# One layer pair of a retention / differential-attention encoder on one core: the retention norm's scaling moved from ScalarE to VectorE, and the feed-forward loop's order rewritten

## Chip, cores and metric

The kernel runs on one core of one Trainium2 chip. The metric is device time in microseconds (us), the median of several executions. Engines are named as the profile does: PE is TensorE (PEld its weight loads), DVE is VectorE, ACT is ScalarE, POOL is GpSimd, SP is SyncE.

## What is computed

Two layers, each on 544 rows of width 1024 (512 prompt rows and 32 rows of a running stream). All of it is in float32. A layer is a mixer and a convolutional GLU:

```python
def mixer_output(o_r, g_r, o_d, ga, gb, p, lam_init):
    ret = rmsnorm(o_r, p['ret_norm_g']).reshape(B, L, RET_V) * jax.nn.silu(g_r)
    dif = (rmsnorm(o_d, p['diff_norm_g']) * (1.0 - lam_init)).reshape(B, L, DIFF_W)
    y = jax.nn.sigmoid(ga) * (ret @ p['w_branch_a']) + jax.nn.sigmoid(gb) * (dif @ p['w_branch_b'])
    return y @ p['w_out']

def conv_glu(h, prev, p):
    u = h @ p['w_up']                                  # 1024 -> 2 * 2816
    pad = jnp.concatenate([prev, u], axis=1)
    c = p['conv_b'] + p['conv_w'][0] * pad[:, 0:L]     # three taps along the rows
    for j in range(1, CONV_W):
        c = c + p['conv_w'][j] * pad[:, j:j + L]
    a, g = jnp.split(c, 2, axis=-1)
    return (jax.nn.silu(g) * a) @ p['w_down'], pad[:, -(CONV_W - 1):]
```

`o_r` is the output of the retention branch (4 heads of 256), `o_d` that of the differential attention (8 heads of 128).

## The kernel before

Each engine has its own program, written out by hand; engines meet at semaphores only, and every engine runs its instructions strictly in the written order. A layer is a row of phases: S (input norm), D (four times: two attention heads), R (twice: two retention heads), M (gates, branch and output projections), F and G (the two halves of the feed-forward: 11 up units, then 8 down units each).

**Weights.** Every product is made of three matmuls (high x high, high x low, low x high parts). A weight unit of 128 x 2048 is loaded by SP into `raw` (two slots); ACT copies it, rounded, to `whi` in two halves (`hi`, L1007); POOL subtracts the halves to get the rest `wlo` (`lo`, L490), both of its inputs from SBUF, and raises `w_ready`. PE starts unit j after `w_ready` j. ACT's `hi` of unit j+1 waits for PE's end of unit j-1, which frees the slot.

**Retention, phase R.** Two heads per turn. At a head's end ACT squares the outputs into `ssr` (L1458), copies the state to `sout` (L1260) and issues two DMAs (L1265). DVE makes `msr` (L1806), POOL the power -0.5 in `rsr` (L539), DVE multiplies it by `rs1` (L1809), and ACT scales `oret` by it, five instructions (L1271). The next head's `hi` is behind that in ACT's order, and the next head's first bank evictions (L1234) behind the `hi`.

**Phase M.** 16 units of 4 tiles (t = 0..3), each tile 24 matmuls. Units 0 and 1 are gate projections; DVE evicts each tile with `raw_gate` (L1835, one input in PSUM), multiplies kept gates with `kept_gate` (L1840, both inputs in SBUF) and sums squares with `sums_of_dif` (L1817). Ahead of each tile of units 2 and 3 PE transposes a chunk of `oret` (`ret_chunk`, L669); the first of these waits, before, for ACT's work of the earlier phase alone. POOL's order is lo 1, lo 2, power dif0, power dif1, lo 3, ...

**Up loop of F and G.** Unit j gives four tiles: (s=1, half 0), (1, 1), (0, 0), (0, 1), s=1 being the gate g. DVE evicts each to `up` (`evict`, L1931, L1934, L1936; one input in PSUM). Each s then needs ACT's first tap (`first_tap`, L1364, out to `ca[:, s]`) and DVE's second and third (`taps`, two instructions of L1943, both tensor inputs in SBUF). ACT makes `th` by tanh (L1370), DVE `gated` (L1950) and `product` (L1957) give `af`, ACT rounds it to `act` (`gated_hi`, L1375), and DVE takes the rest (`product_lo`, L1963). Before, iteration j of DVE is

```python
evict(j, 1, 0); evict(j, 1, 1)
taps(j - 1, 0); product(j - 1)
taps(j, 1); product_lo(j - 1)
evict(j, 0, 0); gated(j); evict(j, 0, 1)
```

and of ACT `hi(j+1, 0)`, `hi(j+1, 1)`, `first_tap(j-1, 0)`, `last_rows(j-1)` (L1382), `state_rows(j+1)` (L1392), `first_tap(j, 1)`, `gated_hi(j-1)`, `half_tanh(j)`. PSUM banks alternate between even and odd units, so that PE may be up to a unit ahead of the evictions. After unit 10 the last product goes evict, first tap, taps, product, `gated_hi`, `product_lo`, and PE, which meanwhile has done all other parts of the first down tiles (60 matmuls), waits for it (L961).

Of the kernel before, what the change touches and what calls it, by code (L numbers as in the profile page):

```python
# [45 lines left out]
ALU = mybir.AluOpType  # L46
# [188 lines left out]
def program(nc, A, known):  # L235
# [4 lines left out]
    with ctx:  # L240
# [18 lines left out]
        msr = sb("msr", [P, TILES])  # L259
        rsr = sb("rsr", [P, TILES])  # L260
# [221 lines left out]
        def pool_program(S):  # L482
# [27 lines left out]
            with S.layers() as l:  # L510
# [23 lines left out]
                with S.body("R") as i:  # L534
                    for hh in range(2):
                        for j in range(3 * hh + 1, 3 * hh + 4):
                            lo("R", j)
                        e.wait_ge(*S.at("dve_step", ("ms", "ret", hh)))
                        e.tensor_tensor(rsr[:, :], msr[:, :], mhalf[:, 0:TILES], ALU.pow).then_inc(*S.up("pool_step", ("rstd", "ret", hh)))  # L539
                with S.body("M"):  # L540
                    lo("M", 1)
                    lo("M", 2)
                    power(20, "dif0", 0)
                    power(20, "dif1", 20)
                    for j in range(3, 17):
                        lo("M", j)
# [10 lines left out]
        def pe_program(S):  # L557
# [121 lines left out]
            with S.layers():  # L679
# [200 lines left out]
                with S.body("M"):  # L880
# [10 lines left out]
                    def ret_chunk(c):  # L891

                        if c == 0:
                            e.wait_ge(*S.at("act_step", k=0))
                        feature_transposes(lambda m: oret[0:ROWS[m], c, m, :], f"s{c % 2}", ("ret", c), 1, 1)
# [96 lines left out]
        def act_program(S):  # L992
# [69 lines left out]
            with S.layers() as l:  # L1062
# [137 lines left out]
                with S.body("R") as i:  # L1200
                    prev = None
                    t = 0
                    for hh in range(2):
# [63 lines left out]
                        e.wait_ge(*S.at("dve_step", ("rsr", hh)))  # L1267
                        for m in range(TILES):
                            r = ROWS[m]
                            v = oret[0:r, ds((i * 2 + hh) * 2, 2), m, :]  # L1270
                            e.activation(v, v, ACT.Copy, scale=rsr[0:r, m:m + 1]).then_inc(  # L1271
                                *S.up("act_step", key=("oret", hh) if m == NT else None))
# [76 lines left out]
                def feed_forward(phase):  # L1349
# [52 lines left out]
                    for j in range(FB):  # L1402
                        if j:
                            hi(phase, j + 1, 0)
                            hi(phase, j + 1, 1)
                            first_tap(j - 1, 0)
                            last_rows(j - 1)
                        if 0 < j < FB - 1:
                            state_rows(j + 1)
                        first_tap(j, 1)  # L1410
                        if j:
                            gated_hi(j - 1)
                        half_tanh(j)
# [48 lines left out]
        def dve_program(S):  # L1462
# [86 lines left out]
            with S.layers() as l:  # L1549
# [139 lines left out]
                with S.body("R") as i:  # L1689
                    for hh in range(2):  # L1690
# [68 lines left out]
                        def gated(ib):  # L1759
# [44 lines left out]
                        e.wait_ge(*S.at("act_free_t", ("os", hh)))  # L1804
                        e.wait_ge(*S.own())
                        e.tensor_scalar(msr[:, :], ssr[:, :, ds(head, 1)].rearrange("p m h -> p (m h)"), 1.0 / RET_DV, EPS,  # L1806
                                        ALU.mult, ALU.add).then_inc(*S.up("dve_step", key=("ms", "ret", hh)))
                        e.wait_ge(*S.at("pool_step", ("rstd", "ret", hh)))
                        e.tensor_tensor(rsr[:, :], rsr[:, :], rs1[:, :], ALU.mult).then_inc(*S.up("dve_step", key=("rsr", hh)))  # L1809
                with S.body("M"):  # L1810

                    e.wait_ge(*S.at("act_free_o", k=0))
                    e.wait_ge(*S.at("act_free_t", k=0))
                    def sums_of_dif(q):
                        e.wait_ge(*S.at("act_step", ("sqd", q)))
                        e.wait_ge(*S.own())
                        e.tensor_reduce(ss[:, q * 20:q * 20 + 20], squares_of_dif[:, :, :].rearrange("p m (h d) -> p (m h) d", h=4), AX, ALU.add).then_inc(  # L1817
                            *S.up("dve_step", key=("ssd", q)))
                        mean(20, HW, f"dif{q}", q * 20)
# [22 lines left out]

                    def ret_lo(c):
# [14 lines left out]
                    for t in range(4):  # L1858
                        raw_gate(1, t)
                        if t % 2:  # L1860
                            kept_gate(2 + t // 2)
                        if t == 2:
                            sums_of_dif(1)
# [55 lines left out]
                def feed_forward(phase):  # L1919
# [27 lines left out]
                    def gated(j):  # L1947
                        e.wait_ge(*S.at("act_step", ("th", j)))
                        e.wait_ge(*S.own())
                        e.scalar_tensor_tensor(out=th[:, :], in0=th[:, :], scalar=1.0, in1=ca[:, 1, :],  # L1950
                                               op0=ALU.add, op1=ALU.mult).then_inc(*S.up("dve_step"))

                    def product(j):
# [3 lines left out]
                        e.scalar_tensor_tensor(out=af[:, :], in0=th[:, :], scalar=0.5, in1=ca[:, 0, :],  # L1957
# [17 lines left out]
                    for j in range(FB):  # L1975
                        if j >= 2:
                            e.wait_ge(*S.at("act_step", ("cs", j - 2)))
                        evict(j, 1, 0)
                        evict(j, 1, 1)
                        if j:  # L1980
                            taps(j - 1, 0)
                            product(j - 1)
                        taps(j, 1)
                        if j:
                            product_lo(j - 1)
# [123 lines left out]
```

## Time and profile before

| | us |
|---|---|
| median of 3 runs | 2385.72 (2383.57 to 2388.49) |
| the profiled execution, its own time | 2388.49 |
| its span in the profile | 2386.6 |
| PE busy in the span | 2297.6 (96%) |
| DVE, ACT, POOL busy | 1131.4 (47%), 966.5 (40%), 851.3 (36%) |
| granted clock of PE, mean | 0.993 |

Matmuls are pipelined: one takes some 290 ns from start to end, but a new one starts about every 125 ns, so a busy PE row shows that none of the pauses was longer than that overlap. Busy shares of the other engines are low, but they work in chains that hand over from one to another.

### The profile page before, as it was taken

The page shows a single profiled execution, that of the slowest core. Times are in us where ns is not written, and L with a number is a line of the kernel's source. Part 1 is how long each engine was busy: PE and PEld are TensorE (multiplying, and loading weights), DVE is VectorE, ACT ScalarE, POOL GpSimd, SP SyncE. Part 2 cuts the span into 40 slices and gives each one's busy share as a digit, 9 for nine tenths or more (in the row PEclk, how much of TensorE's full clock was granted, in tenths as well). Part 3 has the DMA queues.
Part 4 walks back from the last instruction along what each step waited for, and adds up shares of the span by engine and source line. Part 5 has one row for each costly group of instructions (what it writes and reads, how often), then busy time and mean ns, then how long its engine had stood idle before and what let it go on. Part 6 is the DMA issues. An engine that isn't in the chain of part 4 may idle for free.

```text
span 2386.6 us, 50229 instructions
## 1 busy us (share of the span) xinstructions
PE 2297.6 (96%) x17560; PEld 2188.9 (92%) x17560; DVE 1131.4 (47%) x1918; ACT 966.5 (40%) x1829; POOL 851.3 (36%) x380
## 2 busy tenths in 40 slices
PE   5999999999999999999999999999999999999999
PEld 5788889889999999999988898798999999999999
DVE  3644453333545576156344644533345455742663
ACT  3544553333423343244335545533343234422443
POOL 3243232223433343343451342232333443434433
PEclk9999999999999999999999999999999999999999
DMA  4132212121222222322232122122122222223223
GB/s 150 51 102 70 85 60 68 60 90 60 89 72 89 83 88 70 108 89 73 80 99 72 63 83 85 51 83 86 60 72 75 72 89 89 84 75 101 90 67 105
DMA packets 81237, 193.28 MB, mean 81 GB/s; under 512 B 7232, under 2 KB 36000, under 8 KB 81056
## 3 DMA queue, kind: packets, MB, share of 16 engines
q1 hardware_dynamic: 59120, 172.38, 22.0%
q10 hardware_dynamic: 21936, 18.56, 2.4%
q8 instruction: 104, 1.70, 0.3%
q14 instruction: 77, 0.63, 0.1%
HBM read 177.50 MB, written 13.42 MB: 80 GB/s over the span
## 4 chain that ended last, share of the span: by engine, by line
issue 57%; PE 25%; POOL 14%; DVE 2%; ACT 1%; POOLq 0%; DVEq 0%; ACTq 0%
POOL wlo L490 11%; PE ps L602 6%; PE ps L604 6%; PE ps L603 6%; POOL rstd L496 3%; PE ps L961 2%; PE ps L962 2%; PE ps L963 2%; DVE ca L1943 1%; PE ps L641 0%; PE ps L642 0%; PE ps L643 0%; PE ps L669 0%; DVE af L1957 0%; DVE odif L1828 0%
## 5 line engine op out<-in xcount | busy, mean ns | idle before, releaser
L490 POOL TENSOR_TENSOR wlo<-raw,whi 128x1024 fp32r<-128x1024 f32 (+1 forms) x330 | 758.7, 2320 | 1338.4 <-ACT whi L1007 1338.4
L602 PE MATMUL ps<-hl,whi 128*128 128x272 f32 x2496 | 723.6, 290 | 2.4 <-DVE hl L1847 2.4
L604 PE MATMUL ps<-hl,wlo 128*128 128x272 f32 x2496 | 719.6, 288 | 0.0
L603 PE MATMUL ps<-hl,whi 128*128 128x272 f32 x2496 | 718.2, 288 | 0.0
L602 PEld LDWEIGHTS ps<-hl,whi 128*128 128x128 f32 x2496 | 471.6, 189 | 4.3 <-issue 2.8
L604 PEld LDWEIGHTS ps<-hl,wlo 128*128 128x128 f32 x2496 | 470.1, 188 | 0.0
L603 PEld LDWEIGHTS ps<-hl,whi 128*128 128x128 f32 x2496 | 469.7, 188 | 0.0
L641 PE MATMUL ps<-whi,hl 128*128 128x256 f32 x1536 | 446.6, 291 | 11.7 <-ACT rk L1234 10.2
L642 PE MATMUL ps<-wlo,hl 128*128 128x256 f32 x1536 | 438.9, 286 | 0.0
L643 PE MATMUL ps<-whi,hl 128*128 128x256 f32 x1536 | 438.1, 285 | 0.0
L1007 ACT ACTIVATE whi<-raw 128x1024 fp32r<-128x1024 f32 (+1 forms) x330 | 313.2, 996 | 224.0 <-PE ps L963 177.2
L641 PEld LDWEIGHTS ps<-whi,hl 128*128 128x128 f32 x1536 | 296.4, 193 | 18.9 <-ACT rk L1234 11.5
L642 PEld LDWEIGHTS ps<-wlo,hl 128*128 128x128 f32 x1536 | 295.7, 193 | 1.1
L643 PEld LDWEIGHTS ps<-whi,hl 128*128 128x128 f32 x1536 | 296.5, 193 | 0.0
L961 PE MATMUL ps<-act,whi 128*128 128x272 f32 (+1 forms) x704 | 206.1, 293 | 8.1 <-DVE act L1963 7.9
L962 PE MATMUL ps<-act,whi 128*128 128x272 f32 (+1 forms) x704 | 205.8, 292 | 0.0
L963 PE MATMUL ps<-act,wlo 128*128 128x272 f32 (+1 forms) x704 | 204.8, 291 | 0.0
L1943 DVE SCALAR_TENSOR_TENSOR ca<-up,par,ca 128x546 f32<-128x546 f32 x176 | 167.0, 949 | 79.5 <-ACT ca L1364 59.5
L961 PEld LDWEIGHTS ps<-act,whi 128*128 128x128 f32 x704 | 134.6, 191 | 9.9 <-DVE act L1963 8.8
L963 PEld LDWEIGHTS ps<-act,wlo 128*128 128x128 f32 x704 | 134.4, 191 | 0.0
L962 PEld LDWEIGHTS ps<-act,whi 128*128 128x128 f32 x704 | 134.4, 191 | 0.0
L1364 ACT ACTIVATE ca<-up,par 128x546 f32<-128x546 f32 x88 | 74.5, 846 | 66.0 <-DVE up L1936 46.1
(214 smaller groups left out, 2926.5 us busy)
## 6 DMA issues: line engine op xcount, KB each, us to landing
raw<-in_w_units_dram SPq DMA_DIRECT2D x266, 512.0 KB, 4.7
raw<-in_w_down_units_dram SPq DMA_DIRECT2D x64, 352.0 KB, 3.3
out_new_k_prompt_dram<-rawk ACTq DMA_DIRECT2D x8, 512.0 KB, 3.0
out_new_v_prompt_dram<-vd ACTq DMA_DIRECT2D x8, 512.0 KB, 3.0
x<-in_x_dram ACTq DMA_DIRECT2D x8, 272.0 KB, 11.4
out_y_dram<-x SPq DMA_DIRECT2D x8, 272.0 KB, 5.7
kc_n<-in_cache_k_dram SPq DMA_DIRECT2D x8, 256.0 KB, 2.9
vc_n<-in_cache_v_dram SPq DMA_DIRECT2D x8, 256.0 KB, 3.3
```

Source lines behind the costliest of these rows:

```text
L490: ins = e.tensor_tensor(wlo[:, s, a:b], raw[:, s, a:b], whi[:, s, a:b].bitcast(F32), ALU.subtract)
L602: e.matmul(out, wh, hi, start=(c == 0), stop=False)
L603: e.matmul(out, wh, lo, start=False, stop=False)
L604: ins = e.matmul(out, wl, hi, start=False, stop=(c == KC - 1))
L641: e.matmul(out, hi, wh, start=(c == 0), stop=False)
L642: e.matmul(out, hi, wl, start=False, stop=False)
L643: ins = e.matmul(out, lo, wh, start=False, stop=(c == KC - 1))
L961: e.matmul(out, wh, hi, start=(k == 0), stop=False)
L962: e.matmul(out, wh, lo, start=False, stop=False)
L963: ins = e.matmul(out, wl, hi, start=False, stop=(k == FB - 1))
L1007: e.activation(whi[:, s, a:b], raw[:, s, a:b], ACT.Copy).then_inc(*S.up("hi_ready", ("hi", j, part)))
L1943: e.scalar_tensor_tensor(out=ca[:, s, :], in0=up[:, j % 2, s, v:v + GP], scalar=w(2 + v, j, s), in1=ca[:, s, :], op0=ALU.mult, op1=ALU.add ...
```

## The change

Two independent edits. (1) The scaling of `oret` by the retention norm is taken out of phase R (DVE's `msr`, POOL's power, DVE's product, ACT's five scalings of each head). In M, DVE makes the mean of all four heads at once, POOL takes one power of 20 columns between lo 1 and lo 2, and DVE multiplies by `rs1` and scales `oret` itself in five instructions of 1024 elements per partition (`scale_ret`), set between the evictions of unit 1; `ret_chunk(0)` on PE now waits for the last of them. `sums_of_dif(1)` comes after it. (2) In the up loop ACT's `first_tap(j-1, 0)` goes between the halves of `hi(j+1)`, and `gated_hi(j-1)` ahead of `state_rows` and `first_tap(j, 1)`; DVE does `taps(j-1, 0)` first, then `evict(j, 1, 0)`, `product`, `product_lo`, and only then `evict(j, 1, 1)`. `gated` writes to `ca[:, 1]` in place of `th`.

```diff
--- before.py
+++ after.py
@@ -256,8 +256,6 @@
         rs1 = sb("rs1", [P, TILES])
         hr = sb("hr", [P, TILES])
         ms5 = sb("ms5", [P, TILES])
-        msr = sb("msr", [P, TILES])
-        rsr = sb("rsr", [P, TILES])
         one = sb("one", [P, 1])
         hl1 = sb("hl1", [P, KC, 2, TOK], F32R)
         xs = sb("xs", [P, KC, 2, DEC], F32R)
@@ -535,10 +533,9 @@
                     for hh in range(2):
                         for j in range(3 * hh + 1, 3 * hh + 4):
                             lo("R", j)
-                        e.wait_ge(*S.at("dve_step", ("ms", "ret", hh)))
-                        e.tensor_tensor(rsr[:, :], msr[:, :], mhalf[:, 0:TILES], ALU.pow).then_inc(*S.up("pool_step", ("rstd", "ret", hh)))
                 with S.body("M"):
                     lo("M", 1)
+                    power(20, "ret", 40)
                     lo("M", 2)
                     power(20, "dif0", 0)
                     power(20, "dif1", 20)
@@ -891,7 +888,7 @@
                     def ret_chunk(c):
 
                         if c == 0:
-                            e.wait_ge(*S.at("act_step", k=0))
+                            e.wait_ge(*S.at("dve_step", ("oret", "done")))
                         feature_transposes(lambda m: oret[0:ROWS[m], c, m, :], f"s{c % 2}", ("ret", c), 1, 1)
 
                     spread("s0", "s0b")
@@ -1264,12 +1261,6 @@
                             e.wait_ge(*S.at(w, key))
                             e.dma_start(A[name][ds(l, 1), 0, ds(i * 2 + hh, 1)].rearrange("a h d e -> d (a h e)"),
                                                  sout[:, b, :]).then_inc(*S.up(f"st_out{b}", ("st", hh), n=16))
-                        e.wait_ge(*S.at("dve_step", ("rsr", hh)))
-                        for m in range(TILES):
-                            r = ROWS[m]
-                            v = oret[0:r, ds((i * 2 + hh) * 2, 2), m, :]
-                            e.activation(v, v, ACT.Copy, scale=rsr[0:r, m:m + 1]).then_inc(
-                                *S.up("act_step", key=("oret", hh) if m == NT else None))
                 with S.body("M"):
                     for j in range(16):
                         kind = j // 4
@@ -1402,14 +1393,13 @@
                     for j in range(FB):
                         if j:
                             hi(phase, j + 1, 0)
+                            first_tap(j - 1, 0)
                             hi(phase, j + 1, 1)
-                            first_tap(j - 1, 0)
                             last_rows(j - 1)
+                            gated_hi(j - 1)
                         if 0 < j < FB - 1:
                             state_rows(j + 1)
                         first_tap(j, 1)
-                        if j:
-                            gated_hi(j - 1)
                         half_tanh(j)
                     first_tap(FB - 1, 0)
                     hi(phase, FB + 1, 0)
@@ -1801,16 +1791,11 @@
                         e.scalar_tensor_tensor(out=sout[:, 1, :], in0=sin[:, :], scalar=g32[:, ds(head, 1)],
                                                in1=pv("s1", P, RET_DV), op0=ALU.mult, op1=ALU.add).then_inc(
                             *S.up("dve_free_s1", ("snew", hh)))
-                        e.wait_ge(*S.at("act_free_t", ("os", hh)))
-                        e.wait_ge(*S.own())
-                        e.tensor_scalar(msr[:, :], ssr[:, :, ds(head, 1)].rearrange("p m h -> p (m h)"), 1.0 / RET_DV, EPS,
-                                        ALU.mult, ALU.add).then_inc(*S.up("dve_step", key=("ms", "ret", hh)))
-                        e.wait_ge(*S.at("pool_step", ("rstd", "ret", hh)))
-                        e.tensor_tensor(rsr[:, :], rsr[:, :], rs1[:, :], ALU.mult).then_inc(*S.up("dve_step", key=("rsr", hh)))
                 with S.body("M"):
 
                     e.wait_ge(*S.at("act_free_o", k=0))
                     e.wait_ge(*S.at("act_free_t", k=0))
+                    mean(20, RET_DV, "ret", 40, ssr[:, :, :].rearrange("p m h -> p (m h)"))
                     def sums_of_dif(q):
                         e.wait_ge(*S.at("act_step", ("sqd", q)))
                         e.wait_ge(*S.own())
@@ -1840,6 +1825,14 @@
                         e.tensor_tensor(mer[:, c, :], mer[:, c, :], spread_rstd[:, :], ALU.mult).then_inc(
                             *S.up("dve_step", key=("ga", c)))
 
+                    def scale_ret(m):
+                        r = ROWS[m]
+                        v = oret[0:r, :, m, :].rearrange("p (h t) d -> p h t d", t=2)
+                        rs = rstd[0:r, 40 + m * 4:44 + m * 4].unsqueeze(2).unsqueeze(3).broadcast_to([r, RET_HEADS, 2, P])
+                        e.wait_ge(*S.own())
+                        e.tensor_tensor(v, v, rs, ALU.mult).then_inc(
+                            *S.up("dve_step", key=("oret", "done") if m == NT else None))
+
                     def ret_lo(c):
                         g = column(l, RET_G + c % 2)
                         e.wait_ge(*S.at(f"act_free_s{c % 2}", ("ret", c)))
@@ -1855,12 +1848,23 @@
                             kept_gate(t // 2)
                         if t == 2:
                             sums_of_dif(0)
-                    for t in range(4):
-                        raw_gate(1, t)
-                        if t % 2:
-                            kept_gate(2 + t // 2)
-                        if t == 2:
-                            sums_of_dif(1)
+                    raw_gate(1, 0)
+                    e.wait_ge(*S.at("pool_step", ("rstd", "ret")))
+                    e.wait_ge(*S.own())
+                    v = rstd[:, 40:60].rearrange("p (m h) -> p m h", m=TILES)
+                    e.tensor_tensor(v, v, rs1[:, :].unsqueeze(2).broadcast_to([P, TILES, RET_HEADS]), ALU.mult).then_inc(
+                        *S.up("dve_step"))
+                    scale_ret(0)
+                    raw_gate(1, 1)
+                    kept_gate(2)
+                    scale_ret(1)
+                    raw_gate(1, 2)
+                    scale_ret(2)
+                    scale_ret(3)
+                    raw_gate(1, 3)
+                    kept_gate(3)
+                    scale_ret(4)
+                    sums_of_dif(1)
                     for j in (2, 3):
                         for t in range(4):
                             ret_lo(4 * (j - 2) + t)
@@ -1947,14 +1951,14 @@
                     def gated(j):
                         e.wait_ge(*S.at("act_step", ("th", j)))
                         e.wait_ge(*S.own())
-                        e.scalar_tensor_tensor(out=th[:, :], in0=th[:, :], scalar=1.0, in1=ca[:, 1, :],
+                        e.scalar_tensor_tensor(out=ca[:, 1, :], in0=th[:, :], scalar=1.0, in1=ca[:, 1, :],
                                                op0=ALU.add, op1=ALU.mult).then_inc(*S.up("dve_step"))
 
                     def product(j):
                         if j:
                             e.wait_ge(*S.at("act_step", ("ahi", j - 1)))
                         e.wait_ge(*S.own())
-                        e.scalar_tensor_tensor(out=af[:, :], in0=th[:, :], scalar=0.5, in1=ca[:, 0, :],
+                        e.scalar_tensor_tensor(out=af[:, :], in0=ca[:, 1, :], scalar=0.5, in1=ca[:, 0, :],
                                                op0=ALU.mult, op1=ALU.mult).then_inc(*S.up("dve_step", key=("af", j)))
 
                     def product_lo(j):
@@ -1973,16 +1977,16 @@
                         norm_mean("t")
                         spread_copy("mm0", 1.0)
                     for j in range(FB):
+                        if j:
+                            taps(j - 1, 0)
                         if j >= 2:
                             e.wait_ge(*S.at("act_step", ("cs", j - 2)))
                         evict(j, 1, 0)
+                        if j:
+                            product(j - 1)
+                            product_lo(j - 1)
                         evict(j, 1, 1)
-                        if j:
-                            taps(j - 1, 0)
-                            product(j - 1)
                         taps(j, 1)
-                        if j:
-                            product_lo(j - 1)
                         evict(j, 0, 0)
                         gated(j)
                         evict(j, 0, 1)
```

## Rows read from the trace of the kernel before

**Rows 1.** Waits of PE, whole span: us in total, times, longest.
```profile
PE ps L641 <- ACT rk L1234: 10.2, 6, 2.2
...
PE ps L961 <- DVE act L1963: 7.9, 4, 2.0
```

**Rows 2.** Timeline at a head's end in R: start, us, engine, line, idle before.
```profile
477.06 0.34 ACTq L1265 DMA_DIRECT2D ut_state_ret_sample_dram<-sq  x1
478.65 2.11 ACT L1271 ACTIVATE oret<-oret,rsr  x5 [2.33 <-DVE rsr L1809]
481.48 2.00 ACT L1007 ACTIVATE whi<-raw 128x1024 fp32r<-128x1024 f32 x2 [0.72 <-issue]
...
483.90 0.39 PE L641 MATMUL ps<-whi,hl 128*128 128x256 f32 x1 [2.24 <-ACT rk L1234]
```

**Rows 3.** Timeline of one turn of the up loop.
```profile
897.47 1.99 ACT L1007 ACTIVATE whi<-raw 128x1024 fp32r<-128x1024 f32 x2
...
898.59 4.81 POOL L490 TENSOR_TENSOR wlo<-raw,whi 128x1024 fp32r<-128x1024 f32 x2 [7.12 <-ACT whi L1007]
...
901.46 0.41 DVE L1934 TENSOR_TENSOR up<-ps,spread_rstd 128x240 f32<-128x240 f32 x1 [1.65 <-PE ps L604]
...
902.11 1.88 DVE L1943 SCALAR_TENSOR_TENSOR ca<-up,par,ca 128x546 f32<-128x546 f32 x1
...
904.14 0.79 DVE L1943 SCALAR_TENSOR_TENSOR ca<-up,par,ca 128x546 f32<-128x546 f32 x1
```

**Rows 4.** Timeline of a stretch of M, DVE and POOL.
```profile
656.85 3.58 DVE L1828 TENSOR_TENSOR odif<-odif,rstd 128x512 f32<-128x512 f32 x2
...
657.51 5.18 POOL L490 TENSOR_TENSOR wlo<-raw,whi 128x1024 fp32r<-128x1024 f32 x2 [7.58 <-ACT whi L1007]
```

**Rows 5.** Groups of instructions by line and shape: busy us, mean ns of one.
```profile
L1963 DVE TENSOR_TENSOR act<-af,act 128x546 fp32r<-128x546 f32 x44 | 32.0, 728 | 5.0 <-ACT act L1375 3.6
...
L1720 DVE TENSOR_TENSOR sT<-rk,small 128x640 f32<-128x640 f32 x8 | 6.6, 826 | 0.3
...
L1364 ACT ACTIVATE ca<-up,par 128x546 f32<-128x546 f32 x88 | 74.5, 846 | 66.0 <-DVE up L1936 46.1 <-ACT up L1392 10.3 <-ACT whi L1007 9.6
...
L1370 ACT ACTIVATE th<-ca 128x546 f32<-128x546 f32 x44 | 29.2, 663 | 62.4 <-DVE ca L1943 62.4
```

**Rows 6.** Timeline of DVE at the first units of F (814, 817) and of G.
```profile
814.95 0.18 DVE L1936 TENSOR_TENSOR up<-ps,spread_rstd 128x32 f32<-128x32 f32 x1
...
817.27 0.41 DVE L1934 TENSOR_TENSOR up<-ps,spread_rstd 128x240 f32<-128x240 f32 x1 [1.66 <-PE ps L604]
...
1013.53 0.41 DVE L1934 TENSOR_TENSOR up<-ps,spread_rstd 128x240 f32<-128x240 f32 x1 [0.85 <-PE ps L604]
```

**Rows 7.** Timeline from the last eviction of an up loop to PE's restart.
```profile
925.51 0.41 DVE L1934 TENSOR_TENSOR up<-ps,spread_rstd 128x240 f32<-128x240 f32 x1 [1.84 <-PE ps L604]
...
932.95 0.18 DVE L1936 TENSOR_TENSOR up<-ps,spread_rstd 128x32 f32<-128x32 f32 x1
...
935.06 3.97 POOL L490 TENSOR_TENSOR wlo<-raw,whi 128x704 fp32r<-128x704 f32 x2 [9.17 <-ACT whi L1007]
...
937.50 2.12 DVE L1957 SCALAR_TENSOR_TENSOR af<-th,ca 128x546 f32<-128x546 f32 x1
...
941.29 0.40 PE L961 MATMUL ps<-act,whi 128*128 128x272 f32 x1 [2.02 <-DVE act L1963]
```

**Rows 8.** Timeline of M's unit 1 and the first transposes of `oret`.
```profile
601.33 4.76 POOL L490 TENSOR_TENSOR wlo<-raw,whi 128x1024 fp32r<-128x1024 f32 x2 [6.01 <-ACT whi L1007]
...
603.80 0.44 DVE L1835 TENSOR_TENSOR tb<-ps,spread_rstd 128x272 f32<-128x272 f32 x1 [2.55 <-PE ps L604]
...
604.28 2.40 DVE L1840 TENSOR_TENSOR mer<-mer,spread_rstd 128x544 f32<-128x544 f32 x1
...
609.52 0.77 PE L669 MATMUL ps<-small,oret 128*128 128x128 f32 x5
```

**Rows 9.** Busy time by stretch: PE, PEld, DVE, ACT, POOL, then PE's granted clock.
```profile
1144.90:1148.30 3.40, 3.40 (x18) 3.40 (x17) 0.41 (x2) 2.46 (x4) 2.73 (x2) 0.50 0.00 0
1148.40:1151.80 3.40, 3.40 (x29) 3.40 (x28) 0.83 (x2) 0.00 (x0) 0.50 (x1) 1.00 0.47 132
...
865.20:877.20 12.00, 12.00 (x98) 12.00 (x97) 8.58 (x13) 5.76 (x10) 4.88 (x4) 1.00 0.26 87
```

## The prediction, on record before the changed kernel was run

> **What bounds the kernel now.** I read the page first: PE is busy for 2297.6 of 2386.6 us and its clock was granted at 0.993, so what a reordering can win is PE's pauses, and what it can lose is a chain on the other engines that grows longer than PE's own work. Then the waits of PE. Those that the change can touch are small: 10.2 us behind ACT's evictions in R, and 7.9 us for the last `product_lo` of the four up loops [rows 1]. Then the timeline in three places: a head's end in R, a turn of the up loop with its tail, and M's unit 1. In the up loop PE has no pause at all: evictions that wait for PE stand at 817.27 and, seven units later, at 901.46, so a unit lasts 84.19 / 7 = 12.03 us [rows 3, 6], and a unit's stretch is busy throughout [rows 9]. The other engines must therefore finish a turn within 12.03 us.
>
> The reader is to see one more thing in these rows, on which all depends: **a DVE instruction with both inputs in SBUF doesn't run beside POOL's `lo`, it waits for its end.** `taps` alone takes 0.79; the one that started at 902.11 took 1.88 and ended at 903.99, which is 0.59 behind POOL's end at 898.59 + 4.81 = 903.40 [rows 3]. Evictions, with one input in PSUM, keep their length (0.41 at 901.46, inside the same POOL pair). Two such DVE instructions in a row are each held: in M the second of a pair that began at 656.85 ended at 660.43; POOL's second half had been ready, took its turn behind that DVE instruction and ended at 657.51 + 5.18 = 662.69, that is 2.26 later [rows 4], and its pair was 5.18 long instead of 4.81. So at a POOL half's end the waiting DVE instruction goes, then POOL's next half, then the next DVE instruction.
>
> **Part 1, R: what is removed.** At a head's end ACT has issued its DMAs at 477.06 + 0.34 = 477.4, waits for the power, scales until 480.76 and starts `hi` at 481.48; PE restarts at 483.90 after 2.24 idle [rows 2]. Without the scaling ACT starts some 3.4 us earlier (477.4 and the same 0.72 of issue), more than the 2.24. So all 10.2 us of this wait go: **-10.2**. Nothing else of R changes its place, and POOL's next `lo` only comes sooner.
>
> **Part 1, M: what is added.** PE now waits ahead of `ret_chunk(0)`; today it starts at 609.52 without a pause [rows 8]. Costs: 512 + 128 elements per partition take 826 ns and 546 take 728 [rows 5], some 1.0 ns an element, so one `scale_ret` of 1024 is 0.83 + 384 x 1.0 = 1.22 us. In order, for DVE in unit 1: the eviction of tile 0 ends at about 601.3 (one tile, 3.0, ahead of the one at 603.80), `rs1`'s product to 601.5. `scale_ret(0)` starts at 601.55, inside `lo`, which began at 601.33 and whose first half ends at 603.75; it ends at 603.75 + 1.05 = 604.8. Eviction to 605.3. POOL's second half ends at 604.8 + 2.3 = 607.1; `kept_gate` (held today too, 2.40 long) ends 0.59 behind it, 607.7; `scale_ret(1)` 609.0; eviction 609.5; `scale_ret(2)` and (3) 611.95; eviction 612.4; `kept_gate` 613.2; `scale_ret(4)` 614.45. PE goes on at about 614.6 instead of 609.52: 5.1 a layer, **+10.2**. If nothing is held, DVE keeps up with PE's tiles and only an eviction, a `kept_gate` and `scale_ret(4)` lie behind the last one (0.44 + 0.73 + 1.22 and hand-overs): 2.6 a layer. If POOL's power, which follows its second half, also holds DVE, about 3.5 more: 8.6. No row shown has that case, and I take 5.1, between the two. `sums_of_dif(1)` comes 7 us later and with it power dif1 and `lo` 3, but unit 3 starts some 15 us after `ret_chunk(0)`, which covers it.
>
> **Part 2, the up loop.** No instruction is added; the order makes a ring. ACT's `first_tap(j-1, 0)` now comes right behind `hi(j+1, 0)`, whose end also starts POOL's first half, so both of DVE's `taps(j-1, 0)` fall into POOL's two halves, and DVE has everything else of the turn behind them. From one `half_tanh`'s end to the next:
> - `hi` first half 1.04 (two, overlapped, are 1.99) and POOL's first half 0.08 + 2.4 [rows 3]: 3.5
> - first tap instruction, held, 0.59 behind POOL's end; it has been waiting since `hi`'s end + 0.3 + 0.85 + 0.2: 0.6
> - POOL's second half, ready since `hi`'s end + 2.2: 2.3; second tap instruction 0.6 [rows 4]: 2.9
> - `evict(j, 1, 0)` 0.48, `product` 0.76, hand-over and `gated_hi` 0.77 (the length of `th`, 663 ns), hand-over and `product_lo` 0.85 [rows 5]: 2.85
> - `evict(j, 1, 1)` 0.54, hand-over 0.31, `first_tap(j, 1)` 0.85 [rows 5]: 1.7
> - hand-over 0.23, two taps of 0.79 with 0.15 between [rows 3], hand-over and `half_tanh` 0.8: 2.75
>
> Sum 14.3 us against PE's 12.03: **2.3 too long each turn.** In the old order ACT did both `hi` halves first, DVE used the wait for PE's second tile, and `product_lo` lay behind `taps(j, 1)`; so DVE stood idle until PE gave the tile (1.65 at 901.46) and no ring closed. In the new order the first delay is absorbed (PE is a unit ahead), then `hi` and `lo` of the next unit come late, PE waits for `w_ready`, and what is left shows at the tail. Wherever it shows, the total is DVE's lateness at the last eviction. It starts at 3.9 in F (815.13 against a tile that PE ended at 817.27 - 6.0) and 0.6 in G (1013.53 + 0.5, waited for PE) [rows 6]. Nine turns of 2.3 add 20.6; the tenth, whose `hi` and `lo` are of 704 columns in place of 1024 (3.97 against 4.81, some 1.2 less in the ring), adds 1.1: 25.6 and 22.3. Today it is 933.13 against 925.51 + 6.0, that is 1.6 [rows 7]. From there on the tail is the same in both kernels and PE waits at its end already (2.02 at 941.29), so each microsecond counts: 24.0 in F, 20.7 in G, 44.7 a layer, **+89.4**. The bounds: hand-overs known to 0.3 us a turn give 77 to 101.
>
> A rule of the Trainium skill bears on this (SBUF — State Buffer, section SBUF: two separate sides): VectorE with two SBUF inputs and GpSimd share a port pair as an exclusive lock for the whole instruction. The rows above agree, 1.88 and 2.40 in place of 0.79 and 0.73. The page's section A bandwidth-pool intuition that's wrong tells of a blocked party going on some 0.115 us after the release; with the full 0.79 of a tap behind it, an estimate by that page, a held tap would end 0.9 behind POOL and the loops would cost 25 us more. The trace's 0.59 decides.
>
> **Sum.** 2388.49 (the profiled execution's own time) - 10.2 + 10.2 + 89.4 = 2477.9. That execution was 2.8 above the median of the runs, 2385.72, so by the median 2475.
>
> **The rivals.**
> - *Only one tap is held.* If `taps`' second instruction gets in ahead of POOL's second half, 2.9 of the ring becomes 0.94 and a turn is 12.35. Lateness then grows by 0.3 a turn: F +5, G +2, both layers +15: 2401. For: POOL's second half needs `hi`'s second half, which now comes after a first tap. Against: that is done 1.04 + 1.1 + 0.1 behind `hi`'s first, 0.9 before DVE could issue the second tap. It decides if that `hi` ends over 0.9 later than I have it. Chance 0.12.
> - *The other side, faster: the ring stays under PE's pace.* Place: between `hi(j+1, 0)` and the end of `taps(j-1, 0)`, which I put at 7.0 us. The rest of the ring is 7.3, so it decides at 12.03 - 7.3 = 4.7. Unheld, that stretch is 4.1 and a turn 11.4. Then DVE is on time at the last eviction, the 7.9 of the tails go as well, and M costs 2.6 a layer: 2386 - 10 - 8 + 5 = 2373. Against: the held tap at 902.11 and a held `product` at 937.50 (2.12 long, ended 939.62, 0.59 behind POOL's 939.03) [rows 3, 7]. Chance 0.06.
> - *The clock falls in the new pauses.* In the 3.4 us from 1144.90, behind the wait in a tail, the granted clock was 0.50 (1.2 GHz) and PE started 18 matmuls in place of 29 [rows 9], 11 x 0.125 = 1.4 us lost. In the loop 2.3 us of waiting for `w_ready` cover that; behind the four tails (some 6 us of pause each) and the two waits in M they don't: +8, 2483. Chance 0.10.
> - *The edits do nothing*, since PE's slack of a unit absorbs the loop's delay: 2386. Against: the slack ends with the loop, and the tail waits for the same chain. Chance 0.02.
>
> **How the numbers follow.** The forecast has 0.70: 2475, its own range 2455 to 2495 (loops 77 to 101; M 5 to 17 and R 8 to 10, which seldom err with them). Range 2448 to 2500: it takes in the clock's case and leaves out one tap held, the faster case and no change, 0.20. Under 0.2% of the time, 4.8 us, a measurement of this kernel can hardly tell from none. Faster 0.06, within 0.02, slower 0.92.
>
> **What would show it.** L1943's mean rises from 0.95 us to some 1.7, with pairs of 5 us; evictions L1934 no longer wait for PE, DVE's ring shows turns of 14.3; PE waits for POOL `wlo` some 2.3 us a unit from unit 4 or 5 on, 12 to 15 us a loop, and some 6 at the tail instead of 2; PE L669 waits 5 us for DVE `oret` twice; L641 behind ACT `rk` is gone. What would make it wrong: taps of 0.79 ahead of POOL's second half, or `hi` coming late for its own reasons.

## The result and the profile after

The changed kernel takes 2481.23 us (median; 2480.75 to 2485.64) where the kernel before, run beside it, took 2384.64: the ratio is 1.0406, 95% interval 1.0389 to 1.0424. That is 96.6 us slower; forecast were 89 and a time of 2475, in a range of 2448 to 2500. The profiled execution has a span of 2479.1, 92.5 more than before; the sums below are made in spans.

The waits of PE come first. One row a group: us in total, times, longest. The rows that answer to [rows 1] are the first two and the last.

```profile
PE ps L599 <- POOL wlo L488: 41.8, 26, 1.9
PE ps L958 <- DVE act L1967: 32.6, 8, 5.8
...
PE ps L666 <- DVE oret L1833: 9.7, 2, 4.9
...
PE ps L638 <- ACT rk L1231: 1.3, 2, 0.7
```

PE's wait behind ACT in R fell from 10.2 to 1.3. Two waits for `oret` and 26 waits for `wlo` are new, and the tails' wait for `act` rose from 7.9 to 32.6, in eight pieces instead of four. The forecast had one pause at a tail; PE waits there twice, once ahead of the down units (for `product_lo` of unit 9) and once at the last product.

Next a turn of the up loop in F, in order of time. The first block is ACT, the second POOL, the third DVE; the first two columns are the start and the length in us, and in brackets stands the idle time before and what ended it. They answer to [rows 3].

```profile
884.65 0.66 ACT L1361 ACTIVATE th<-ca 128x546 f32<-128x546 f32 x1 [2.06 <-DVE ca L1947]
885.21 1.04 ACT L1004 ACTIVATE whi<-raw 128x1024 fp32r<-128x1024 f32 x1
887.04 0.85 ACT L1355 ACTIVATE ca<-up,par 128x546 f32<-128x546 f32 x1 [0.78 <-DVE up L1940]
887.79 1.04 ACT L1004 ACTIVATE whi<-raw 128x1024 fp32r<-128x1024 f32 x1
...
886.34 2.41 POOL L488 TENSOR_TENSOR wlo<-raw,whi 128x1024 fp32r<-128x1024 f32 x1 [8.92 <-ACT whi L1004]
888.91 2.62 POOL L488 TENSOR_TENSOR wlo<-raw,whi 128x1024 fp32r<-128x1024 f32 x1 [0.16 <-ACT whi L1004]
...
888.12 4.00 DVE L1947 SCALAR_TENSOR_TENSOR ca<-up,par,ca 128x546 f32<-128x546 f32 x2 [1.41 <-ACT ca L1355]
892.16 0.44 DVE L1935 TENSOR_TENSOR up<-ps,spread_rstd 128x272 f32<-128x272 f32 x1
892.63 0.73 DVE L1961 SCALAR_TENSOR_TENSOR af<-ca 128x546 f32<-128x546 f32 x1
894.25 0.73 DVE L1967 TENSOR_TENSOR act<-af,act 128x546 fp32r<-128x546 f32 x1 [0.89 <-ACT act L1366]
...
902.24 4.02 DVE L1947 SCALAR_TENSOR_TENSOR ca<-up,par,ca 128x546 f32<-128x546 f32 x2 [1.41 <-ACT ca L1355]
```

The reader is to see a ring that closes. The pair of taps takes 4.00 instead of 1.72 and ends at 892.12, 0.59 behind the end of POOL's second half (888.91 + 2.62 = 891.53). The next pair starts at 902.24, so a turn is 902.24 - 888.12 = 14.12 us, with PE's unit at 12.03 [rows 3, 6]. No eviction in it waits for PE any more (L1938, the second-half eviction, waits for PE 6.8 us in the whole run, 89.0 before).

Then what PE sees of it, the first matmul of three neighbouring units:

```profile
877.55 0.38 PE L599 MATMUL ps<-hl,whi 128*128 128x272 f32 x1 [1.85 <-POOL wlo L488]
...
891.67 0.39 PE L599 MATMUL ps<-hl,whi 128*128 128x272 f32 x1 [1.86 <-POOL wlo L488]
...
905.81 0.39 PE L599 MATMUL ps<-hl,whi 128*128 128x272 f32 x1 [0.33 <-POOL wlo L488]
```

Units start 14.12 and 14.14 apart, so PE loses 2.1 us a unit, of which its idle row shows some 1.85. The idle time of the third is short, but the unit isn't: between them the granted clock was at its lower level (0.50, 1.2 GHz), as the stretch from 893.20 shows beside the one after it (PE, PEld, DVE, ACT, POOL busy, then the clock). In the first PE started 17 matmuls, in the second 30.

```profile
893.20:896.60 3.40, 3.40 (x17) 3.40 (x17) 1.40 (x4) 1.81 (x4) 0.00 (x0) 0.50 0.84 292
896.70:900.10 3.40, 3.40 (x30) 3.40 (x29) 2.56 (x4) 1.33 (x2) 0.00 (x0) 1.00 0.00 0
```

So this fall of the clock inside the loop costs nothing: it only fills the wait for `wlo`. The tail of F answers to [rows 7], DVE and PE. The first row is the last eviction of unit 0, far above, from which the lateness is counted:

```profile
815.81 0.18 DVE L1940 TENSOR_TENSOR up<-ps,spread_rstd 128x32 f32<-128x32 f32 x1
...
960.55 2.08 DVE L1961 SCALAR_TENSOR_TENSOR af<-ca 128x546 f32<-128x546 f32 x1
...
950.56 0.39 PE L958 MATMUL ps<-act,whi 128*128 128x272 f32 x1 [4.22 <-DVE act L1967]
964.30 0.39 PE L958 MATMUL ps<-act,whi 128*128 128x272 f32 x1 [4.35 <-DVE act L1967]
```

From unit 0's last eviction to PE's restart it is 964.30 - 815.99 = 148.3, where before it was 941.29 - 815.13 = 126.2 [rows 6, 7]: 22.1 longer in F. In G the same stretch starts and ends at

```profile
1038.40 0.18 DVE L1940 TENSOR_TENSOR up<-ps,spread_rstd 128x32 f32<-128x32 f32 x1
...
1188.34 0.59 PE L958 MATMUL ps<-act,whi 128*128 128x272 f32 x1 [5.81 <-DVE act L1967]
```

which is 149.8, and before it was 1143.56 - 1014.03 = 129.5 (1014.03 by [rows 6], the end by the row below): 20.2 longer.

```profile
1143.56 0.39 PE L961 MATMUL ps<-act,whi 128*128 128x272 f32 x1 [1.93 <-DVE act L1963]
```

Two layers of 22.1 + 20.2 make 84.6 us. Behind PE's restart the longer pauses cost more. From the restart to the last eviction of the down units the four halves take 62.09, 62.78, 62.10 and 62.86, where before they took 60.56, 61.98, 62.09 and 60.49: together 4.7 more. In the 3.4 us behind the restarts the granted clock was 0.58, 0.50, 0.60 and 0.50, before 1.00, 0.70, 0.71 and 1.00.

Last M, DVE in unit 1 and PE's first transposes, answering to [rows 8]:

```profile
594.82 5.77 POOL L488 TENSOR_TENSOR wlo<-raw,whi 128x1024 fp32r<-128x1024 f32 x2 [5.79 <-ACT whi L1004]
...
594.98 3.33 DVE L1833 TENSOR_TENSOR oret<-oret,rstd 128x1024 f32<-128x1024 f32 x1
...
598.81 2.35 DVE L1825 TENSOR_TENSOR mer<-mer,spread_rstd 128x544 f32<-128x544 f32 x1
601.20 1.22 DVE L1833 TENSOR_TENSOR oret<-oret,rstd 128x1024 f32<-128x1024 f32 x1
...
606.69 1.21 DVE L1833 TENSOR_TENSOR oret<-oret,rstd 32x1024 f32<-32x1024 f32 x1
...
608.03 1.35 PE L666 MATMUL ps<-small,oret 128*128 128x128 f32 x5 [4.87 <-DVE oret L1833]
614.20 0.77 PE L666 MATMUL ps<-small,oret 128*128 128x128 f32 x5
```

The first scaling is held by POOL's first half (3.33 for 1.22), `kept_gate` by the second half (2.35 for 0.72), and PE waits 4.87. The transposes then take 1.35 instead of 0.77: the granted clock was 0.50 from 608.03 to 611.43. One chunk and its tile take 614.20 - 608.03 = 6.17 us.

### The profile page after: what moved, and what is told of

Its sections match the earlier page's. It is cut to its first block, busy times and chain, and to the rows that moved or that the text cites. A ratio compares the mean times of both kernels' runs of the same rounds, so it can differ in the third digit from the quotient of the medians.

```text
span 2479.1 us, 50079 instructions
## 1 busy us (share of the span) xinstructions
PE 2323.7 (94%) x17560; PEld 2208.6 (89%) x17560; DVE 1210.4 (49%) x1916; ACT 950.5 (38%) x1789; POOL 858.6 (35%) x374
## 4 chain that ended last, share of the span: by engine, by line
issue 42%; PE 34%; POOL 10%; DVE 10%; ACT 3%; ACTq 1%; DVEq 0%; POOLq 0%
POOL wlo L488 8%; DVE ca L1947 4%; PE ps L638 3%; PE ps L639 3%; PE ps L640 3%; PE ps L599 3%; PE ps L600 3%; PE ps L601 3%; PE ps L958 2%; PE ps L959 2%; PE ps L960 2%; POOL rstd L494 1%; ACT ca L1355 1%; PE ps L727 1%; PE ps L666 1%
## 5 line engine op out<-in xcount | busy, mean ns | idle before, releaser
L488 POOL TENSOR_TENSOR wlo<-raw,whi 128x1024 fp32r<-128x1024 f32 (+1 forms) x330 | 768.3, 2344 | 1559.2 <-ACT whi L1004 1558.4
L599 PE MATMUL ps<-hl,whi 128*128 128x272 f32 x2496 | 732.4, 293 | 44.2 <-POOL wlo L488 41.8
L600 PE MATMUL ps<-hl,whi 128*128 128x272 f32 x2496 | 724.7, 290 | 0.0
L599 PEld LDWEIGHTS ps<-hl,whi 128*128 128x128 f32 x2496 | 477.8, 191 | 51.7 <-issue 50.1
L601 PEld LDWEIGHTS ps<-hl,wlo 128*128 128x128 f32 x2496 | 476.7, 191 | 0.0
L600 PEld LDWEIGHTS ps<-hl,whi 128*128 128x128 f32 x2496 | 476.4, 191 | 0.0
L1947 DVE SCALAR_TENSOR_TENSOR ca<-up,par,ca 128x546 f32<-128x546 f32 x176 | 233.0, 1324 | 138.7 <-ACT ca L1355 125.2
L958 PE MATMUL ps<-act,whi 128*128 128x272 f32 (+1 forms) x704 | 209.3, 297 | 32.6 <-DVE act L1967 32.6
L959 PE MATMUL ps<-act,whi 128*128 128x272 f32 (+1 forms) x704 | 208.5, 296 | 0.0
L958 PEld LDWEIGHTS ps<-act,whi 128*128 128x128 f32 x704 | 137.6, 195 | 34.6 <-DVE act L1967 21.2
L959 PEld LDWEIGHTS ps<-act,whi 128*128 128x128 f32 x704 | 137.3, 195 | 0.0
```

The costliest lines, as they stand in the source:

```text
L488: ins = e.tensor_tensor(wlo[:, s, a:b], raw[:, s, a:b], whi[:, s, a:b].bitcast(F32), ALU.subtract)
L599: e.matmul(out, wh, hi, start=(c == 0), stop=False)
L600: e.matmul(out, wh, lo, start=False, stop=False)
L601: ins = e.matmul(out, wl, hi, start=False, stop=(c == KC - 1))
L958: e.matmul(out, wh, hi, start=(k == 0), stop=False)
L959: e.matmul(out, wh, lo, start=False, stop=False)
```

## The experiments

Theory: POOL's `lo` holds each DVE instruction with two SBUF inputs to its own end; in the new order both `taps` are held inside a chain that runs once round in a turn, and this makes the loss. Rivals: part 1 has a share; the order's hand-overs are too long by themselves; DVE is slowed by shared bandwidth and not held; one engine's order alone is the cause.

**Each part alone.** Two kernels take one half of the diff each.

> Part 1 alone: the retention norm's scaling in M, the up loop in its old order. Theory (the loop's ring makes the loss; part 1 gives up 9 us of waits in R and pays 9.7 in M): within 5 us of before, PE's waits for DVE oret still 9.7, L641 behind ACT rk under 2. Rival (part 1 has a share in the loss, since M comes late into F): 10 us or more slower than before.

> Part 2 alone: the up loop's new order, phases R and M as before. Theory: all of the loss, 90 to 97 us slower than before, with the turns of 14.1 us. Rival (the two parts need each other): under 80.

Measured: part 1 alone 2389.49, ratio 1.0017 (1.0008 to 1.0026) to before's 2385.35, 4.1 us slower; part 2 alone 2475.65, ratio 1.0377 (1.0361 to 1.0393), 90.3 slower. Together 94.4, against 96.6 for both. The loop makes the loss. Part 1 was expected to come out even and doesn't quite; its waits are as expected (9.7 for `oret`, 1.3 in R), and the rest is in the tile behind PE's wait. Here are transposes of part 1's kernel, then of the kernel before:

```profile
609.44 1.35 PE L666 MATMUL ps<-small,oret 128*128 128x128 f32 x5 [4.86 <-DVE oret L1834]
616.01 0.77 PE L666 MATMUL ps<-small,oret 128*128 128x128 f32 x5
```

```profile
609.52 0.77 PE L669 MATMUL ps<-small,oret 128*128 128x128 f32 x5
613.36 0.77 PE L669 MATMUL ps<-small,oret 128*128 128x128 f32 x5
```

One chunk and one tile take 6.57 us behind the wait and 3.84 without it, and in that stretch the granted clock was 0.53:

```profile
608.60:612.00 3.40, 2.56 (x10) 2.17 (x11) 3.37 (x2) 2.12 (x3) 0.00 (x0) 0.53 0.00 0
```

In the second layer they take 6.26, and 3.83 before. So M costs this kernel 2 x 4.86 + 2.73 + 2.43 = 14.9 us, and 14.9 - 8.9 = 6.0 net lies within the interval of its time (1.9 to 6.2 slower). In the changed kernel the two stretches are 6.17 and 6.23 long, 2.33 and 2.40 more than before, and M costs 4.87 + 4.85 + 2.33 + 2.40 = 14.5 us, not 10.2.

**Which engine's order.** The first takes the changed kernel and puts DVE's loop back (`gated` still writes to `ca`), the second puts ACT's `hi` halves together again. The code in this edit, and in the last one further down, is written short.

```diff
+evict(j, 1, 0); evict(j, 1, 1)
+if j: taps(j - 1, 0); product(j - 1)
+taps(j, 1)
+if j: product_lo(j - 1)
-if j: taps(j - 1, 0)
-evict(j, 1, 0)
-if j: product(j - 1); product_lo(j - 1)
-evict(j, 1, 1); taps(j, 1)
```

> The changed kernel with DVE's loop back in the old order, ACT's still in the new. The ring is then shorter: product_lo no longer stands ahead of the second eviction, but the held pair of taps stays. Theory (held taps in a ring; my own addition of hand-overs, lengths and holds gives 13.1 us a turn for this order): 40 to 60 us slower than before. Rival (DVE's order alone is the cause): within 10 us of before. Rival (ACT's order alone is the cause): as slow as the changed kernel, 90 or more.

```diff
 hi(phase, j + 1, 0)
-first_tap(j - 1, 0)
 hi(phase, j + 1, 1)
+first_tap(j - 1, 0)
```

> The changed kernel with both halves of hi ahead of first_tap(j-1, 0) again, all else new. Theory: POOL's first half starts at the same time, the first tap instruction still falls into it and is held to the same end, so the ring keeps its length: within 8 us of the changed kernel. Rival (the tap between the halves of hi is what costs, as it makes hi's second half and so w_ready late): at least 30 us faster than the changed kernel.

Measured: 2430.92 with DVE's old order (45.6 slower than before, as the theory had it), 2479.79 with `hi` first (94.4 slower, 1.4 less than the change). DVE in the first, then DVE in the second:

```profile
895.22 3.76 DVE L1947 SCALAR_TENSOR_TENSOR ca<-up,par,ca 128x546 f32<-128x546 f32 x2 [0.40 <-ACT ca L1355]
...
908.39 3.76 DVE L1947 SCALAR_TENSOR_TENSOR ca<-up,par,ca 128x546 f32<-128x546 f32 x2 [0.39 <-ACT ca L1355]
```

```profile
888.93 3.58 DVE L1947 SCALAR_TENSOR_TENSOR ca<-up,par,ca 128x546 f32<-128x546 f32 x2 [1.84 <-ACT ca L1355]
...
903.05 3.58 DVE L1947 SCALAR_TENSOR_TENSOR ca<-up,par,ca 128x546 f32<-128x546 f32 x2 [1.83 <-ACT cs L1373]
```

Turns are 13.17 (13.1 was expected) and 14.12. In the second the taps come later, are held less long, and end at the same point: it is POOL's end that paces, not the tap's start. DVE's new order isn't needed for a loss: ACT's makes some 41 us with DVE's old one (45.6 less the 4.1 of part 1), and DVE's adds some 50 on top. DVE's new order with all of ACT's old one wasn't run; the second kernel undoes only one of ACT's two moves.

**Hold or shared bandwidth.** The changed kernel with POOL's pieces cut in two, in F and G.

```diff
-ins = e.tensor_tensor(wlo[:, s, a:b], raw[:, s, a:b], whi[:, s, a:b].bitcast(F32), ALU.subtract)
+pieces = 2 if phase in GROUP else 1
+for q in range(pieces):
+    a2, b2 = a + q * (b - a) // pieces, a + (q + 1) * (b - a) // pieces
+    ins = e.tensor_tensor(wlo[:, s, a2:b2], raw[:, s, a2:b2], whi[:, s, a2:b2].bitcast(F32), ALU.subtract)
```

> The changed kernel with each of POOL's two lo instructions of a unit cut in two, in F and G. The work is the same, with some 0.1 us more overhead a piece. Theory (a DVE instruction with two SBUF inputs waits for the end of the POOL instruction that runs, and gets in between two of them): each tap is held for a piece of 1.3 us at most instead of 2.4, a turn is 13.0 to 13.7 instead of 14.1, and the kernel 20 to 40 us faster than the changed one. Rival (both share the bandwidth, so DVE is slow as long as POOL works): no faster, or a little slower for the overhead.

Measured: 2454.37, ratio 1.0300 (1.0284 to 1.0315), 26.9 faster than the change. POOL, then DVE:

```profile
895.22 5.99 POOL L491 TENSOR_TENSOR wlo<-raw,whi 128x512 fp32r<-128x512 f32 x4 [7.68 <-ACT whi L1007]
...
883.33 3.09 DVE L1950 SCALAR_TENSOR_TENSOR ca<-up,par,ca 128x546 f32<-128x546 f32 x2 [1.41 <-ACT ca L1358]
...
897.00 3.09 DVE L1950 SCALAR_TENSOR_TENSOR ca<-up,par,ca 128x546 f32<-128x546 f32 x2 [1.41 <-ACT ca L1358]
900.60 1.20 DVE L1964 SCALAR_TENSOR_TENSOR af<-ca 128x546 f32<-128x546 f32 x1
```

POOL works longer (5.99 for its four pieces), yet the pair of taps is shorter, 3.09 against 4.00, and the turn 13.67. Shared bandwidth would have made it no shorter; the length of a single POOL instruction is what a tap waits for. The turn gains only 0.45 of the 0.91, because the last piece now holds `product` (1.20 for 0.73, ended 901.80, 0.59 behind POOL's 901.21). The pieces of the down units were cut too, so not all of the 26.9 is the loop's.

**The same loop without the hold.** POOL subtracts 32 columns of each half and fills 992 with zeros, so the low part of the up weights is missing from the up products.

```diff
-ins = e.tensor_tensor(wlo[:, s, a:b], raw[:, s, a:b], whi[:, s, a:b].bitcast(F32), ALU.subtract)
+if phase in GROUP and j < FB:
+    e.tensor_tensor(wlo[:, s, a:a + 32], raw[:, s, a:a + 32], whi[:, s, a:a + 32].bitcast(F32), ALU.subtract)
+    ins = e.memset(wlo[:, s, a + 32:b].bitcast(F32), 0.0)
+else:
+    ins = e.tensor_tensor(wlo[:, s, a:b], raw[:, s, a:b], whi[:, s, a:b].bitcast(F32), ALU.subtract)
```

> The changed kernel with the low part of the up units' weights left out: POOL subtracts 32 columns of each half and fills the other 992 with zeros (memset, which reads nothing and takes some 1 us), so the product of low weights with high inputs is missing in the up projection. PE's work is the same. Theory (the ring only closes because the taps are held): a turn without holds is some 11.2 to 11.4 us, so PE paces the loop again, has no wait for wlo, and the tails' waits are under 1 us: within 8 us of before. Rival (the new order's hand-overs alone are too long): still 40 us or more slower than before.

Measured: 2392.39, ratio 1.0039 (1.0026 to 1.0052): 8.5 slower than before, 88.8 faster than the change. PE has no wait for `wlo`. DVE's pairs of taps behind `hi`, one turn apart:

```profile
827.24 1.72 DVE L1951 SCALAR_TENSOR_TENSOR ca<-up,par,ca 128x546 f32<-128x546 f32 x2 [1.41 <-ACT ca L1359]
...
839.07 1.72 DVE L1951 SCALAR_TENSOR_TENSOR ca<-up,par,ca 128x546 f32<-128x546 f32 x2 [1.41 <-ACT ca L1359]
```

A turn is 11.83: 2.29 less than 14.12, just what the pair lost (4.00 - 1.72 = 2.28). The new order without the hold fits under PE's 12.03, by 0.2. The expectation was 11.2 to 11.4 a turn and tails under 1 us; the tails wait 12.4 in all, because POOL's `lo` of the down units was left as it is and still holds the last tap and the product. The 8.5 us are accounted for: 4.1 are part 1's, and the tails wait 12.4 for 7.9 before, 4.5 more. The run doesn't tell memset's reading nothing from its being short (0.93 us), as both keep it clear of the taps.

**Toward a faster kernel.** The kernel before with one wait more:

```diff
+if phase in GROUP and j == FB + 1 and part == 0:
+    e.wait_ge(*S.at("dve_step", ("af", FB - 1)))
```

> The kernel before with one wait added: POOL's lo of the second down unit waits until DVE has made the last product of the up loop. Theory: this lo holds the last tap and the product today (2.0 and 2.12 us in place of 0.79 and 0.73), so PE's wait of 7.9 us for DVE act shrinks to under 2.5, 5 to 8 us faster than before. Rival (the wait has another cause, or lo then comes too late for PE): no faster.

Measured: 2377.33, ratio 0.9970 (0.9960 to 0.9981), 6.6 us faster. The wait added to POOL shortens `taps` and `product` (DVE), and PE's pause at the tail falls from 2.02 to 0.17:

```profile
932.03 1.73 DVE L1945 SCALAR_TENSOR_TENSOR ca<-up,par,ca 128x546 f32<-128x546 f32 x2 [1.41 <-ACT ca L1366]
933.79 0.73 DVE L1959 SCALAR_TENSOR_TENSOR af<-th,ca 128x546 f32<-128x546 f32 x1
...
936.95 0.40 PE L963 MATMUL ps<-act,whi 128*128 128x272 f32 x1 [0.17 <-DVE act L1965]
```

The best version adds part 1 to it, with POOL's power ahead of `lo` 1 and the scalings spread from unit 0 on:

```diff
 with S.body("M"):
+    power(20, "ret", 40)
     lo("M", 1)
-    power(20, "ret", 40)
...
+raw_gate(0, 0); (rstd * rs1); scale_ret(0); raw_gate(0, 1); kept_gate(0); scale_ret(1)
+raw_gate(0, 2); sums_of_dif(0); raw_gate(0, 3); kept_gate(1); scale_ret(2)
+raw_gate(1, 0); scale_ret(3); raw_gate(1, 1); kept_gate(2); scale_ret(4)
+raw_gate(1, 2); sums_of_dif(1); raw_gate(1, 3); kept_gate(3)
```

> Part 1 with the old loop, the tail's wait as above, and the scaling of oret set earlier: POOL takes the power ahead of lo 1, and DVE scales from the first eviction of unit 0 on, done by the third tile of unit 1. Theory: PE's wait for DVE oret is gone (under 0.5), the 9 us of R and 6 of the tails are won: 2368 to 2374, 11 to 17 faster than before. Rival (the scaling in M costs wherever it stands, by DVE's backlog at bank evictions): PE waits elsewhere in M, 2380 or more.

Measured: 2373.43, ratio 0.9954 (0.9941 to 0.9968), 10.5 faster than before, just short of the 11 expected. `oret` still made PE wait, 3.1 us. One more version has `scale_ret(4)` ahead of `kept_gate(2)`, run beside the same kernel again.

> The best version so far with scale_ret(4) one place earlier, ahead of kept_gate(2). Theory (each DVE instruction with two SBUF inputs that stands beside lo is held to the end of one POOL half): scale_ret(4) is now held by the first half of lo 2 alone and ends 3 us or more sooner, kept_gate(2) takes the other hold and nobody waits for it; PE's waits for DVE oret (3.1) go, and the kernel is 2 to 5 us faster than that version: 2368 to 2372. Rival (the wait moves on to the next bank or unit): the same 2373.

> The version before that again, on the same chip and beside the same runs, for the comparison with it: 2373.

Measured: 2371.66 and 2371.24, ratios 0.9950 (0.9937 to 0.9963) and 0.9942 (0.9929 to 0.9955). The first lies inside the expected range, but the kernel beside it is as fast: the theory's gain didn't come, and the rival was right. PE's waits in the swapped version:

```profile
PE ps L668 <- DVE hl L1843: 5.5, 4, 2.0
...
PE ps L668 <- POOL wlo L490: 2.0, 2, 1.0
```

The wait for `oret` is gone and stands again at `ret_lo` (`hl`, 1.4 in the kernel beside it) and at `wlo` (none there). DVE's backlog before unit 2 is the same in either order: the eviction behind the two (tile 2 of unit 1) comes 25.8 us behind the start of POOL's power ahead of `lo` 1 in both. The faster kernel found is 0.5% faster than before.

## Why the prediction was right, and where it was off

**The place and the mechanism** hold. The ring, its hold by POOL, the waits for `wlo`, the pause at the tail and the two waits for `oret` are there, and the runs tell them from the rivals: part 2 alone makes 90 us, shorter POOL pieces shorten the turn, and without the hold the turn is under PE's. The Trainium skill's rule (SBUF — State Buffer, SBUF: two separate sides) agrees with what `lo` does here, a pair of taps of 4.00 in place of 1.72. The 0.115 us that the prediction takes from its section A bandwidth-pool intuition that's wrong is given there for DMA descriptors that GpSimd writes behind a VectorE instruction; here held taps ended 0.59 behind POOL, as in [rows 3].

**The turn** was 14.3 forecast, 14.12 measured. From `hi`'s start to the end of the pair it was 892.12 - 885.21 = 6.9 for 7.0, and the rest of the turn 7.2 for 7.3. A loop lost 22.1 and 20.2 instead of 24.0 and 20.7, 84.6 us in all for 89.4.

**R** was 10.2 forecast, 8.9 measured: a wait of 0.7 was left at one head's end of each layer, which the forecast of "more than the 2.24" overlooked.

**M** was 10.2 forecast, 14.5 measured. PE's wait was right (4.87 for 5.1), but the tile behind it ran partly at the lower clock, 2.3 and 2.4 us in the two layers.

**The clock** is the term that was missing. The rival of the falling clock had it at 1.4 us a fall, 8 in all, with a chance of 0.10, and I had left it out of the sum. It came to 4.7 in M and 4.7 behind the tails, 9.4 together, and in M a fall cost 2.4. In the loop it cost nothing, as that rival had said. The measured 2481 lies between the forecast's 2475 and that rival's 2483.

**Together**: 84.6 + 4.7 + 14.5 - 8.9 = 94.9, where the spans differ by 92.5. PE's one long wait at the start was 0.7 shorter (28.1 for 28.8; over all the runs it varies from 26.3 to 28.8); the other 1.7 wasn't separated. That the forecast came within 6.2 us is in part luck: the loops were put 4.8 too high, and the clock, 9.4, was left out.

**What should have shown it** had some wrong signs. L1943's mean was forecast at 1.7 us with pairs of 5; it is 1.32 (L1947 now) with pairs of 4.00. The first tap issues 1.87 us behind `hi`'s end (888.12 - 886.25) and not 1.35, because ACT's `first_tap` first waits 0.78 for an eviction, so it waits less long for the same end. PE's waits for `wlo` came to 41.8, 10.5 a loop, for 12 to 15. At the tail one PE pause of 6 was forecast, where there are two, of 4.22 and 4.35 in F and of 2.69 and 5.81 in G.

## What to carry to other kernels

In a hand-written order, add up the chain once round per turn, hand-overs included, and compare it with the bounding engine's time per turn: busy shares of 47% on DVE and 36% on POOL said nothing of a ring 2 us too long. For each DVE instruction with two SBUF inputs count what is left of POOL's `lo`-like instruction that it meets, and of the next one if two such DVE instructions stand in a row; where it matters, make POOL's pieces shorter or send POOL behind the chain with a wait, if its result has time. A stall taken away at one place (R) and put at another (M) should be priced with the slower matmuls that follow it.

## What the runs showed of the hardware that was not expected

POOL's power (20 columns) didn't hold DVE as `lo` does: two-input scalings beside it had their normal length. The power itself took 4.03 where it takes 3.53 elsewhere.

```profile
600.53 4.03 POOL L494 TENSOR_TENSOR rstd<-ms,mhalf 128x20 f32<-128x20 f32 x1
...
601.20 1.22 DVE L1833 TENSOR_TENSOR oret<-oret,rstd 128x1024 f32<-128x1024 f32 x1
...
602.93 2.49 DVE L1833 TENSOR_TENSOR oret<-oret,rstd 128x1024 f32<-128x1024 f32 x2
```

It reads SBUF as `lo` does. By the Trainium skill (SBUF — State Buffer, SBUF: two separate sides), a GpSimd instruction that reads SBUF and a VectorE one with two SBUF inputs exclude each other for the whole instruction; these rows differ, and the measurement decides for this instruction. The power's extra time fits a wait at its start, behind the DVE instruction that `lo` had held: `kept_gate` ended at 601.16, 0.6 behind the power's start. In the first of the faster versions `scale_ret(4)` stood in that place, ended at 603.51, 1.1 behind the power's start, and the power took 4.51:

```profile
600.22 3.29 DVE L1836 TENSOR_TENSOR oret<-oret,rstd 32x1024 f32<-32x1024 f32 x1
...
602.39 4.51 POOL L496 TENSOR_TENSOR rstd<-ms,mhalf 128x20 f32<-128x20 f32 x1
```

No run was made to test this reading. And a wait of PE can cost half its length again behind it: pauses of 4.85 to 4.87 us in M were followed by 2.3 to 2.7 us of slower matmuls.
